# Norm weights applied in token order at the head of each stage, and residual additions placed behind the next weight tile's split

## What was changed

It does five things.

- The norm's weights are applied where tokens lie on partitions. A tile `G` (`norm_gain`, 128x1024) holds the weights of one norm, the same row on all partitions, loaded by POOL nine times in a run (eight stages and the last norm). `normed` multiplies `x`, the root and `G` in one instruction for each half of 512 columns; TensorE transposes each half when it is there.
- The `gained` step and `HTt` as its target fall away: ScalarE writes `hT_hi` from the transposed piece in PSUM, and VectorE subtracts from PSUM.
- On VectorE `ahead(n + 1)` stands in front of `add_to_x(n)`; the order of the four `low` pieces is 0, 2, 1, 3.
- On ScalarE the split of the next stage's first tile stands in front of `rstd`, except at the first stage. After a feed-forward stage it waits for the last gate and up projection instead of the last but one down projection.
- POOL's loads of the gains stand among its other loads; the parameter table is 64 columns narrower.

```diff
+            def gain(n):
+                if n:
+                    pool.wait_ge(sem("xn_made"), 4 * n)
+                pool.dma_start(G[:], gains_in[n:n + 1, :].broadcast_to([P, D])).then_inc(sem("gain_loaded"), 16)
...
                 for t in range(NTT):
-                    pe.wait_ge(sem("xn_made"), 2 * n + t + 1)
                     for half in range(2):
+                        pe.wait_ge(sem("xn_made"), 4 * n + 2 * t + half + 1)
...
-                    act.wait_ge(sem("hT_made"), 4 * n + i + 1)
+                    act.wait_ge(sem("xT_made"), 4 * n + i + 1)
...
-                    act.wait_ge(sem("down_made"), before[4] + FT - 1)
+                    act.wait_ge(sem("gu_made"), before[4] + FT)
...
-                rstd(n)
+                if n == 0:
+                    rstd(n)
                 if kind.startswith("ffn"):
                     ffn_ahead(tr0, f0, n)
                 else:
                     projections_ahead(n)
+                if n:
+                    rstd(n)
                 hT_split(n)
...
+                dve.wait_ge(sem("gain_loaded"), 16 * (n + 1))
                 for t in range(NTT):
                     dve.wait_ge(sem("rstd_made"), 2 * n + t + 1)
-                    dve.tensor_scalar(xn[:, t, :], X[:, t, :], stat[:, 4 + t:5 + t], None, ALU.mult)\
-                       .then_inc(sem("xn_made"), 1)
...
+                    for half in range(2):
+                        cols = slice(half * 512, (half + 1) * 512)
+                        dve.scalar_tensor_tensor(xn[:, t, cols], X[:, t, cols], stat[:, 4 + t:5 + t], G[:, cols],
+                                                 ALU.mult, ALU.mult).then_inc(sem("xn_made"), 1)
...
+                if n + 1 < len(PHASES):
+                    ahead(n + 1)
                 add_to_x(n, 0.5 if kind.startswith("ffn") else 1.0)
```

More of the change, by code:

```diff
@@ L61 @@
 PAR = Columns()
-for _name, _w in [("g%d" % i, KT) for i in range(8)] + [
+for _name, _w in [
         ("conv_w", 4 * CONV), ("conv_b", 4), ("a_ln_g", 4), ("a_ln_b", 4), ("b_q", 1), ("b_k", 1),
@@ L227 @@
 PLAN = [("even", 0), ("odd", 0)] + [(k, l) for l in range(2) for k in ("ffn1", "mix", "ffn2")]
-NORM_ROW = {("even", 0): 0, ("odd", 0): 1, ("ffn1", 0): 2, ("ffn1", 1): 3, ("mix", 0): 4, ("mix", 1): 5,
-            ("ffn2", 0): 6, ("ffn2", 1): 7}
 TRIPLES = {"even": 12, "odd": 15, "ffn1": FT, "ffn2": FT, "mix": 12}
@@ L254, in parameters @@
     dup = lambda v: np.concatenate([v, v])[:, None]
[L255 to L258, removed]
     put("conv_w", x["a_conv_w"][0].reshape(CONV, 4, P).transpose(2, 0, 1))
@@ L274, in parameters, with norm_gains @@
     return p
+def norm_gains(x):
+    of = {"even": "norm_g", "odd": "norm_g", "ffn1": "ffn1_norm_2", "mix": "mix_norm_2", "ffn2": "ffn2_norm_2"}
+    rows = [x[of[kind]][1 if kind == "odd" else l] for kind, l in PLAN]
+    return np.stack(rows + [x["final_norm_2"]])
 def lora_weights(x):
@@ L350, with build @@
 PAIR0 = {"even": 0, "odd": 4}
-def build(nc, x_in, stream, params, csts, bias_in, lora_in, final_g, vb2, sinks, out):
+def build(nc, x_in, stream, params, csts, bias_in, lora_in, gains_in, vb2, sinks, out):
     ctx = ExitStack()
@@ L380, in build @@
         stat = sb("stat", 8)
+        G = sb("norm_gain", D)
         xn = YT.rearrange("p a b -> p (a b)").rearrange("p (t d) -> p t d", t=NTT)
@@ L534, in build @@
         Yl = kh
-        FG = arena[:, SPLIT_END + KT * T:SPLIT_END + KT * T + D]
         def bc(ap, n):
@@ L629, in _ @@
         def _(pool):
+            def gain(n):
+                if n:
+                    pool.wait_ge(sem("xn_made"), 4 * n)
+                pool.dma_start(G[:], gains_in[n:n + 1, :].broadcast_to([P, D])).then_inc(sem("gain_loaded"), 16)
+            gain(0)
             pool.memset(hpad[:, :, 0:CONV - 1], 0.0)
@@ L640, in _ @@
             pool.dma_start(VB2, vb2.broadcast_to([P, HD])).then_inc(sem("const_loaded"), 16)
-            for kind, l, tr0, jb0, f0, hn0 in PHASES:
-                if kind == "odd":
-                    pool.wait_ge(sem("job_made"), jb0 + len(jobs_of(kind)))
+            for n in range(1, len(PHASES) + 1):
+                gain(n)
+                if n == 1:
+                    pool.wait_ge(sem("job_made"), PHASES[1][3] + len(jobs_of("odd")))
                     pool.dma_start(WIN_BIAS.rearrange("p a b -> p (a b)"), bias_in[:, NH * SPAN:])\
                         .then_inc(sem("window_loaded"), 16)
[L646 to L655, removed]
+                for l in range(2):
+                    m = [i for i, p in enumerate(PHASES) if p[:2] == ("mix", l)][0]
+                    if n == arena_free(m):
+                        if l == 0:
+                            pool.wait_ge(sem("const_loaded"), CONSTS)
+                        pool.wait_ge(sem("x_made"), 4 * n)
+                        pool.dma_start(lora[:], lora_in[l]).then_inc(sem("lora_loaded"), 16)
         @block.tensor
@@ L1265, in hT_split @@
                 for i in range(4):
-                    act.wait_ge(sem("hT_made"), 4 * n + i + 1)
+                    act.wait_ge(sem("xT_made"), 4 * n + i + 1)
                     half, cols = slice(4 * (i % 2), 4 * (i % 2) + 4), slice((i // 2) * P, (i // 2 + 1) * P)
-                    act.activation(Hh[:, half, cols], HTt[:, half, cols], ACT.Copy).then_inc(sem("hT_hi"), 1)
+                    act.activation(Hh[:, half, cols], PS[:, 4 + i, :].rearrange("p (k t) -> p k t", k=4), ACT.Copy)\
+                       .then_inc(sem("hT_hi"), 1)
             now = {}
@@ L1591, in _, with normed @@
             done = Steps(dve, "dve_step")
-            def normed(n, gain):
+            def normed(n):
+                dve.wait_ge(sem("gain_loaded"), 16 * (n + 1))
                 for t in range(NTT):
                     dve.wait_ge(sem("rstd_made"), 2 * n + t + 1)
-                    dve.tensor_scalar(xn[:, t, :], X[:, t, :], stat[:, 4 + t:5 + t], None, ALU.mult)\
-                       .then_inc(sem("xn_made"), 1)
[L1600 to L1610, removed]
-                    dve.wait_ge(sem("hT_hi"), 4 * n + i + 1)
[L1612 to L1620, removed]
+                    for half in range(2):
+                        cols = slice(half * 512, (half + 1) * 512)
+                        dve.scalar_tensor_tensor(xn[:, t, cols], X[:, t, cols], stat[:, 4 + t:5 + t], G[:, cols],
+                                                 ALU.mult, ALU.mult).then_inc(sem("xn_made"), 1)
+                if n == 0:
+                    ahead(n)
+                for i in (0, 2, 1, 3):
+                    half, cols = slice(4 * (i % 2), 4 * (i % 2) + 4), slice((i // 2) * P, (i // 2 + 1) * P)
+                    dve.wait_ge(sem("hT_hi"), 4 * n + i + 1)
+                    dve.tensor_tensor(Hl[:, half, cols], PS[:, 4 + i, :].rearrange("p (k t) -> p k t", k=4),
+                                      Hh[:, half, cols], ALU.subtract).then_inc(sem("hT_lo"), 1)
             now = {}
@@ L2043, in _ @@
             for n, (kind, l, tr0, jb0, f0, hn0) in enumerate(PHASES):
-                normed(n, f"g{NORM_ROW[kind, l]}")
+                normed(n)
                 if kind == "even":
@@ L2068 @@
         "x_in": x["x"][0], "stream": weight_stream(x), "params": parameters(x), "csts": constants(),
-        "bias_in": score_bias(), "lora_in": lora_weights(x), "final_g": x["final_norm_2"][None, :],
+        "bias_in": score_bias(), "lora_in": lora_weights(x), "gains_in": norm_gains(x),
         "vb2": x["c_v_b2"], "sinks": x["d_sinks"],
```

4 lines of the change are left out of this document (2 added, 2 removed).

## The computation

```python
h = _rmsnorm(x, norm_g[layer])                        # each stage begins with a norm and its weights
x = x + jnp.einsum('bse,ed->bsd', y, w_out[layer])    # mixing stages: projections, attention or scan, output projection
x = x + 0.5 * swiglu(rms_norm(x, ffn1_norm[l]), ...)  # feed-forward stages

def rms_norm(x, gain, eps=NORM_EPS):
    y = xf * lax.rsqrt(jnp.mean(xf * xf, axis=-1, keepdims=True) + eps)
    return (y * gain.astype(jnp.float32)).astype(x.dtype)
```

## Baseline

| | us |
|---|---|
| median of 3 runs (lowest, highest) | 1624.86 (1623.61, 1632.08) |
| the profiled execution | 1632.56 |
| its span | 1630.7 |
| TensorE busy in the span | 1508.6 (93%) |
| VectorE, ScalarE busy | 869.0, 693.8 |

### Its profile

How to read it: one execution, slowest core, us unless ns; L and a number is a source line. 1 busy time by engine, 2 the same in 40 slices (tenths; PEclk the granted TensorE clock), 3 DMA queues, 4 the chain that set the end, 5 groups by cost and what they waited for, 6 DMA issues and landing times.

```text
span 1630.7 us, 28502 instructions
## 1 busy us (share of the span) xinstructions
PE 1508.6 (93%) x11898; PEld 1311.2 (80%) x11898; DVE 869.0 (53%) x1343; ACT 693.8 (43%) x1063; POOL 6.5 (0%) x16
## 2 busy tenths in 40 slices
PE   6978899899899989978989998999989978989998
PEld 6964698754899979957589998899979867489997
DVE  4886514583655557635365545654557644265544
ACT  5443325452544446522154444544456422154443
POOL 0000000000000000000000000000000000000000
PEclk9987969799999999979999999999999979999999
DMA  7421444203554544400254454445535300355452
GB/s 285 190 78 39 155 155 155 78 1 117 206 187 175 183 150 156 155 1 4 104 206 176 177 188 167 165 183 193 193 116 194 117 1 3 113 210 180 174 186 103
DMA packets 21886, 229.08 MB, mean 140 GB/s; under 512 B 2464, under 2 KB 2464, under 8 KB 3632
## 3 DMA queue, kind: packets, MB, share of 16 engines
q1 hardware_dynamic: 20880, 221.30, 37.0%
q0 software_dynamic: 928, 6.65, 1.2%
HBM read 226.89 MB, written 1.05 MB: 140 GB/s over the span
## 4 chain that ended last, share of the span: by engine, by line
PE 79%; DVE 11%; ACT 5%; DMA 2%; issue 2%; SPq 0%; DVEq 0%; ACTq 0%
PE PS L692 45%; PE PS L939 14%; PE PS L794 6%; DMA weight_ring<-in_stream 2%; DVE w_lo L1830 2%; PE PS L847 2%; ACT arena L1257 1%; DVE w_lo L1630 1%; DVE arena L1606 1%; PE PS L774 1%; DVE arena L1726 1%; PE PS L1125 1%; PE PS L1061 1%; PE PS L1119 1%; PE PS L763 1%
## 5 line engine op out<-in xcount | busy, mean ns | idle before, releaser
L692 PE MATMUL PS<-hT_hi,w_hi 128*128 128x256 f32 x2136 | 616.1, 288 | 30.5 <-DVE hT_lo L1612 22.8
L692 PE MATMUL PS<-hT_lo,w_hi 128*128 128x256 f32 x2136 | 612.0, 286 | 0.0
L692 PE MATMUL PS<-hT_hi,w_lo 128*128 128x256 f32 x2136 | 611.6, 286 | 0.0
L692 PEld LDWEIGHTS PS<-hT_hi,w_hi 128*128 128x128 f32 x2136 | 417.8, 196 | 39.6 <-issue 36.5
L692 PEld LDWEIGHTS PS<-hT_lo,w_hi 128*128 128x128 f32 x2136 | 417.9, 196 | 4.3 <-issue 1.2
L692 PEld LDWEIGHTS PS<-hT_hi,w_lo 128*128 128x128 f32 x2136 | 417.5, 195 | 0.0
L1830 DVE TENSOR_TENSOR w_lo<-weight_ring,w_hi 128x1024 fp32r<-128x1024 f32 x176 | 207.4, 1220 | 18.3 <-ACT w_hi L1428 18.3
L1836 DVE TENSOR_TENSOR w_lo<-weight_ring,w_hi 128x1024 fp32r<-128x1024 f32 x88 | 107.8, 1226 | 156.8 <-ACT w_hi L1434 156.8
L1428 ACT ACTIVATE w_hi<-weight_ring 128x1024 fp32r<-128x1024 f32 x176 | 175.6, 1046 | 19.5 <-DMA weight_ring<-in_stream 19.5
L1630 DVE TENSOR_TENSOR w_lo<-weight_ring,w_hi 128x1024 fp32r<-128x1024 f32 x107 | 125.8, 1220 | 89.0 <-ACT w_hi L1280 88.8
L939 PE MATMUL PS<-w_hi,act_hi 128*128 128x512 f32 x352 | 138.0, 392 | 0.0
(11 more groups left out here) (271 smaller groups left out, 1496.0 us busy)
## 6 DMA issues: line engine op xcount, KB each, us to landing
weight_ring<-in_stream SPq DMA_DIRECT2D x139, 1536.0 KB, 6.5
arena<-in_bias_in POOLq DMA_DIRECT2D x2, 1536.0 KB, 9.0
consts<-in_csts POOLq DMA_DIRECT2D x1, 1848.0 KB, 7.8
x_res<-in_x_in SPq DMA_DIRECT2D x2, 512.0 KB, 4.0
lora<-in_lora_in POOLq DMA_DIRECT2D x2, 512.0 KB, 5.2
x_out<-yT SPq DMA_DIRECT2D x2, 512.0 KB, 2.6
arena<-in_final_g POOLq DMA_DIRECT2D x1, 512.0 KB, 7.0
params<-in_params SPq DMA_DIRECT2D x1, 292.5 KB, 5.7
```

The lines of the kernel that those rows point to most:

```text
L692: ins = pe.matmul(out, w[a], x[b], start=(start and i == 0), stop=(stop and i == 2))
```

## Forecast, written ahead of the run

Matmuls set the time, so the change could act only where TensorE stands still. Late heads +13.8, after feed-forward -7.1, even to odd -1.6, start -0.2: +4.9 us, median 1629.8, range 1621 to 1638.

## Measured

The edit hardly moved the run time (+0.37%).

| | before | changed |
|---|---|---|
| median of 20 runs, us | 1626.61 | 1633.26 |
| ratio, 95% interval | | 1.0037 [1.0026, 1.0048] |
| the profiled execution, its span, us | 1632.56, 1630.7 | 1637.03, 1635.2 |
| TensorE busy in the span, us | 1508.6 | 1509.2 |
| span less TensorE busy, us | 122.1 | 126.0 |

The changed kernel is slower by 0.37%, some 6 us. The forecast was +4.9 us, 0.30%, and a median of 1629.8 between 1621 and 1638; the profiled spans differ by 4.5. Two of the changed kernel's 20 runs took 2283 and 2891 us where the other 18 lie between 1629 and 1637; they are left out of the ratio, and nothing here shows what held them up.

A forecast was written before the change was run, and what follows sets the result against it.

The forecast's parts named there:

- The late tile: Odd to ffn1 and both mix to ffn2 heads: first Square 7.5 to 7.6 us later, +4.6 each, +13.8 in all.
- The 3.2 on the triple's path: Feed-forward stages: third weight triple requested 12.1 instead of 15.4 us after ScalarE's first Square, 3.2 less.
- What the chain becomes: Heads, from ScalarE's first Square to the first projection matmul: 6.35 us instead of 8.4 to 8.5, 2.1 less.
- Heads after feed-forward: Three heads behind feed-forward stages: each mix head gains 2.0 us, ffn2 to ffn1 gains 3.1, together -7.1.
- Even to odd: Head from even to odd stage: Square 1.0 us later, against a shortening of 2.1 to 3.2; -1.6 taken.
- Start: First head: 1.4 us gained by the shorter head, 1.2 lost to gain loads ahead of the parameters; -0.2.
- The chain that doesn't get short: Rival at the heads: the steps around `hT_hi` and `hT_lo` shorten less; a third lost gives 1636.6; chance 0.15.
- the late tile that doesn't hold the queue: Rival at the three late heads: tile already there, each gains 3.1 us, giving 1606.7; chance 0.04.
- the clock stays up: Rival at two mix heads and even to odd: shorter heads keep TensorE's clock high, 2.6 us each, 1622; chance 0.10.
- Square to matmul: Sign: from ScalarE's first Square to the first projection matmul 6.3 to 6.6 us at every head but the first.
- the gap behind feed-forward stages: Sign at the three heads after feed-forward: TensorE stands still 2 us less than before.
- the wait for the feed-forward `w_lo`: Sign in the feed-forward stages: TensorE's wait for `w_lo` is 0.5 us or less.

The follow-up runs named there:

- the gated kernel: The changed kernel with the old order of the split at stages 0, 2, 4 and 7; ratio 0.9914 to the kernel before.
- the experiment with one queue: The changed kernel with the first gains loaded on SyncE's queue behind the parameters instead of on POOL's; ratio 1.0026 to the kernel before.
- the new norm alone: The changed kernel with the old order of the split at every head, keeping the new norm and gain loads; ratio 0.9917 to the kernel before.
- the new order alone: The kernel before with the split ahead of the norm and additions at all heads but the first, old norm; ratio 1.0131 to the kernel before.

## Review

### Why the prediction was right, point by point

The mechanism held at all three late heads, and it was shown by taking it away. That the total came out within 0.4 us in the profiled executions is in part luck, as the paragraph on the sum says.

**The late tile** was the step that decided, and it went as worked out: counted from the last output matmul, s came 7.7, 7.5 and 7.45 us later (7.6, 7.5 and 7.6 forecast), the gap before the first matmul was 6.2, 6.0 and 5.9 longer (5.7), and TensorE stood still for 13.5 to 13.7 (13). At the third triple 4.6, 5.6 and 4.8 of it were left, for 4.6 each. At the first two the triple decided, as forecast; at the first ffn2 its data also took 7.52 us from the request where they took 6.68 before. At the last ffn2 TensorE did not wait for the triple at all (the feed-forward stages have three such waits for `w_lo` and no longer four): its first projection matmuls ran at 0.50 for 5 us, from 1438.7 on, and no wait was left. The 3.2 on the triple's path was a slip: 15.47 less the 12.0 that the prediction's steps add up to is 3.4. Measured from s, the request came at 422.11 - 409.38 = 12.73 instead of 15.47, 2.7 sooner.

**What the chain becomes** was forecast at 6.35 from s and came out at 6.68 to 6.96. The durations of the pieces were right but for one. By source line, in the changed kernel (columns as in the earlier trace rows):

```profile
L1617 DVE TENSOR_TENSOR hT_lo<-PS,hT_hi x32: 679/682/692, 16.1 to 1439.1; 128x512 fp32r<-128x512 f32 x32
...
L1610 DVE SCALAR_TENSOR_TENSOR yT<-x_res,stat,norm_gain x32: 743/748/754, 12.2 to 1435.8; 128x512 f32<-128x512 f32 x32
...
L1274 ACT ACTIVATE hT_hi<-PS x32: 578/597/599, 14.5 to 1438.1; 128x512 fp32r<-128x512 f32 x32
...
L686 PE MATMUL PS<-consts,yT x128: 272/421/476, 13.1 to 1437.6; 128*128 128x128 f32 x128
```

0.68, 0.75 and 0.60 are within 0.01 of the prices taken for subtraction, multiplication and copy. The transposes were priced at 0.27 and their median here is 0.42: over the transposes the granted clock was 0.50 at the three late heads and 0.53 to 0.74 at the four others behind the start. ScalarE waits for them between its copies. The prediction added 0.2 for this at the late heads alone, without a row for it; it was 0.6 there and 0.3 to 0.6 at the others. Where the clock stayed up through the transposes, in the gated kernel, the head is 6.31, as worked out.

**Heads after feed-forward.** The two mix heads gave 1.6 and 1.7 by the first projection matmul, for 2.0 forecast, and ffn2 to ffn1 gave 2.7 of 3.1 at the third triple (5.4 to 2.7 in the table of sums). Together that is 6.0 for 7.1; the longer transposes make up the difference. But right behind the third triple of the second ffn1 1.5 were lost again: TensorE had waited 1.79 us for `w_lo`, the granted clock was 0.50 from 1041 to 1044, and 48 matmuls took 7.51 instead of 6.02.

**Even to odd** gave 1.7 for 1.6: the table goes from +0.2 to -1.5 at the odd stage's third triple, whose request and data are on the chain of both kernels. That the projection ran at the full clock from its first matmul, where before it was at the low one for 5.0 us, brought nothing more: TensorE reached the third triple sooner and waited 1.91 us for `w_lo` instead of 0.58. The other 1.6 that the table shows by the end of the odd stage came in matmuls that the change does not touch (L847, now L853): 64 of them took 9.45 us instead of 11.03. The granted clock fell to 0.50 at about 215 us in both executions, and the changed kernel had more of them behind it by then. No term had this.

**Start**: -0.3 at the first matmul for -0.2. The parameters land at 9.03 instead of 7.80 and Square moves by 1.24, against 1.2 taken and 1.4 at most. The Trainium skill's rule of turns between queues, in DMA: Bandwidth & Descriptors, section Queues, rings and completion order, would have made it 1.4 by the prediction's estimate; the measured 1.23 at the parameters is near it, and the experiment with one queue takes it back. What the prediction missed is behind the first matmuls: TensorE waits for `w_lo` before 36.76, 1.7 us, since the next triple takes 12.31 us to land. The first projection ran without that wait before.

**The rivals.** The chain that doesn't get short fell with the new norm alone, and the late tile that doesn't hold the queue fell with the timeline. That the clock stays up happened more often than its 0.10 suggests: in the changed kernel's profile it was full from the first projection matmul at five of the eight heads, before at the first alone. Of the three heads that the rival names, even to odd is one, where it brought nothing. The first mix is another: its first 144 projection matmuls took 17.50 us instead of 20.20, 2.7 less for the 2.6 of the rival, but the stage lost as much again further on. At the second mix the projection began at 0.50 as before.

**Signs that failed**: Square to matmul was above the 6.3 to 6.6 announced, the gap behind feed-forward stages was 1.6 to 1.7 shorter and not 2, and the wait for the feed-forward `w_lo` is 1.8 at most, not 0.5. At ffn2 to ffn1 both paths got shorter, the triple's request by 15.72 - 12.93 = 2.8 us from s and the matmuls by 1.6 and by the clock that was up; so the third triple still comes last there. This changes no term, since the triple's path was the one that was costed.

**The sum, and the luck in it.** Each head read at its own place, the terms measured -0.3 (start), -1.7 (even to odd), -1.6, -2.7 and -1.7 (behind feed-forward), +4.6, +5.6 and +4.8 (late): +7.0 for +4.9. What lies in no term brought -2.5 back: +0.5 behind the first projection matmul, -1.6 in the odd stage, +1.5 in the second ffn1, -2.5 in the second mix, the rest -0.4. In the odd stage and the second ffn1 that is the clock, as shown above. In the second mix it is likely the same, and argued only: three stretches of ten us at 0.76 to 0.90 granted clock between 1359 and 1400 in the kernel before have no like in the changed one. So the forecast of the terms was 2 us too low, and the stretches between them hid it in these two executions. The ratio, some 6 us, lies between +4.5 and +7.0.

### What to carry to other kernels

Before a step that waits for a DMA is moved to the front of an in-order queue, look up at each place where it runs what ended the idle time before it: here the work moved ahead of the norm cost next to nothing where the tile had landed, and the whole remaining wait, on both engines behind it, where it hadn't. Such a move can be gated place by place with the same code: here that turned +0.4% into -0.9%. And price short TensorE work that follows an idle stretch at the low clock, from rows of such a stretch. Last, read each term at its own place before calling a sum right: here two errors of 2 us and more cancelled.

### What was not expected of the hardware

The same head ended at three different clocks. At ffn2 to ffn1, over the transposes up to the first projection matmul and for some 3 us behind it, the kernel before shows (columns as in the earlier trace rows):

```profile
1014.00:1020.26 6.26, 2.19 (x16) 1.74 (x17) 5.42 (x9) 3.91 (x8) 0.51 (x1) 1.00 0.27 84
1020.26:1023.50 3.24, 3.23 (x15) 3.24 (x16) 2.82 (x4) 2.75 (x4) 0.00 (x0) 0.50 0.00 0
```

the changed kernel, there and behind the first matmul of mix to ffn2:

```profile
1019.90:1024.05 4.15, 3.49 (x16) 2.74 (x17) 3.47 (x6) 3.03 (x9) 0.53 (x1) 0.59 0.40 144
1024.05:1027.00 2.95, 2.95 (x24) 2.95 (x25) 2.95 (x4) 2.95 (x4) 0.00 (x0) 1.00 0.40 153
828.00:831.00 3.00, 3.00 (x14) 3.00 (x15) 3.00 (x4) 3.00 (x4) 0.00 (x0) 0.50 0.31 113
```

and the gated kernel at ffn2 to ffn1:

```profile
1003.00:1007.00 4.00, 2.62 (x16) 1.71 (x17) 3.78 (x7) 3.54 (x9) 0.53 (x1) 1.00 0.41 134
1007.00:1010.00 3.00, 3.00 (x25) 3.00 (x26) 3.00 (x4) 3.00 (x4) 0.00 (x0) 1.00 0.53 171
```

Before, the transposes ran at the full clock, TensorE then stood still for 3.1 us, and the projection began at 0.50, 1.2 of 2.4 GHz. In the changed kernel the clock fell during the transposes, which follow one another without a pause there (they take longer at the low clock), and was full again for the projection. In the gated kernel it did not fall, there or at five of the other heads. The changed and the gated kernel do the same at this head: the same order, the same 2.0 us of idle time ahead of the transposes. So what TensorE does at the head doesn't settle it alone, and neither does a short pause behind the transposes: at mix to ffn2 the pause was 0.65 us as well and the projection began at 0.50. What decides stays open. The Trainium skill, in TensorE: Matmul & The Clock Gate, section Part 1: The HAM clock gate, calls the low level the default that activity releases. That the three late heads stood at 0.50 by their first Square agrees with it; it would not have told the other heads apart. Nor did all late heads begin the projection low: at odd to ffn1 the granted clock was 0.50 over the transposes and 0.98 in the first us of the projection.

The new norm's further gain may lie here too: TensorE's busy time is 10 to 14 us lower than before in the profiled execution of every other kernel with it, though not in that of the changed kernel. But it is 5 us lower with the new order alone as well, without the new norm. How much of each median is clock and how much is waits stays open to some 6 us, since the profiled executions of the kernel before and of the changed one lie 6 and 4 us above their medians.
